# DeltaNet in a hybrid diffusion step: gate factors made one unit ahead, masks moved to VectorE, conditioning rows spread over the unit

**Profiler page.** One profiled execution on the slowest core, in us unless ns is written; L12 is line 12 of the kernel. 1 busy time (PEld: TensorE's weight loads), 2 busy tenths in 40 slices (PEclk: granted clock), 3 DMA queues, 4 the chain that ended last, 5 costly groups with the idle time before them and its releaser, 6 DMA issues.

```text
span 3180.0 us, 51506 instructions
## 1 busy us (share of the span) xinstructions
PE 2834.8 (89%) x21524; PEld 2516.3 (79%) x21524; DVE 1780.5 (56%) x2706; ACT 1319.6 (41%) x1934; POOL 341.3 (11%) x335
## 2 busy tenths in 40 slices
PE   6998897997799999979988979978699999999992
PEld 5996776666799899769977756667699989899992
DVE  2244445666722222352534456676588888888886
ACT  2123222445222122131342224442477777777773
POOL 0002213000200000100012130011100000000002
PEclk9998997899999999979988978999899999999996
DMA  5233221000112221232122110003699999999993
GB/s 211 80 132 131 82 82 41 19 1 1 54 67 73 80 80 64 89 138 76 54 97 107 56 47 13 1 1 134 233 380 353 375 350 364 365 359 376 354 366 122
DMA packets 76517, 477.43 MB, mean 150 GB/s; under 512 B 10224, under 2 KB 13808, under 8 KB 26864
## 3 DMA queue, kind: packets, MB, share of 16 engines
q1 hardware_dynamic: 52672, 316.84, 26.6%
q0 software_dynamic: 23616, 157.30, 13.1%
HBM read 455.49 MB, written 27.53 MB: 152 GB/s over the span
## 4 chain that ended last, share of the span: by engine, by line
PE 76%; DVE 10%; ACT 5%; issue 4%; DMA 3%; POOL 1%; DVEq 0%; SPq 0%; ACTq 0%
PE psum L1283 15%; PE psum L1182 10%; PE psum L832 8%; PE psum L1305 8%; PE psum L1212 4%; PE psum L1143 4%; PE psum L858 3%; PE psum L1090 3%; DMA ring<-in_ada 2%; PE psum L956 2%; PE psum L1048 2%; PE psum L966 2%; ACT stage_rounded L1581 2%; PE psum L979 2%; PE psum L771 1%
## 5 line engine op out<-in xcount | busy, mean ns | idle before, releaser
L1283 PE MATMUL psum<-stage_rounded 128*128 128x256 f32 x3728 | 571.2, 287 | 11.1 <-DVE stage_rounded L1659 4.3
L1283 PEld LDWEIGHTS psum<-stage_rounded 128*128 128x128 f32 x3728 | 512.4, 191 | 28.3 <-DVE ring_rounded L1659 12.0
L1659 DVE TENSOR_TENSOR ring_rounded<-ring,stage_rounded 128x2048 fp32r<-128x2048 f32 (+1 forms) x145 | 319.4, 2217 | 2.4 <-ACT stage_rounded L1581 2.4
L1659 DVE TENSOR_TENSOR stage_rounded<-stage,stage_rounded 128x2048 fp32r<-128x2048 f32 (+1 forms) x144 | 318.1, 2224 | 0.0
L1581 ACT CAST stage_rounded<-ring 128x2048 fp32r<-128x2048 f32 (+1 forms) x145 | 269.4, 1864 | 44.8 <-PE psum L1305 28.7
L1581 ACT CAST stage_rounded<-stage 128x2048 fp32r<-128x2048 f32 (+1 forms) x144 | 268.7, 1870 | 44.2 <-PE psum L1305 28.4
L1305 PE MATMUL psum<-stage_rounded 128*128 128x512 f32 x940 | 252.0, 394 | 0.1
L1476 ACT ACTIVATE stage<-psum,arena 128x640 f32<-128x640 f32 (+1 forms) x180 | 126.4, 706 | 231.0 <-DVE arena L1984 231.0
L1283 PE MATMUL psum<-ring_rounded,stage_rounded 128*128 128x256 f32 x760 | 215.2, 283 | 0.0
L1305 PEld LDWEIGHTS psum<-stage_rounded 128*128 128x128 f32 x940 | 175.1, 188 | 43.0 <-DVE stage_rounded L1659 3.9
L1090 PEld LDWEIGHTS psum<-stage 128*128 128x128 f32 x1008 | 134.0, 203 | 68.2 <-issue 35.4
(11 more groups left out here) (318 smaller groups left out, 5990.6 us busy)
## 6 DMA issues: line engine op xcount, KB each, us to landing
ring<-in_ada SPq DMA_DIRECT2D x48, 1024.0 KB, 5.0
ring<-in_moe_gu SPq DMA_DIRECT2D x48, 1024.0 KB, 7.0
ring<-in_moe_gu POOLq DMA_DIRECT2D x47, 1024.0 KB, 7.3
stage<-in_moe_gu SPq DMA_DIRECT2D x46, 1024.0 KB, 7.8
stage<-in_moe_gu POOLq DMA_DIRECT2D x46, 1024.0 KB, 7.9
ring<-in_unit SPq DMA_DIRECT2D x22, 1024.0 KB, 4.8
stage<-in_moe_down SPq DMA_DIRECT2D x22, 1024.0 KB, 7.6
stage<-in_moe_down POOLq DMA_DIRECT2D x22, 1024.0 KB, 7.8
```

What stands on the lines that cost most here:

```text
L1283: mm = pe.matmul(bank(h % 2, 0, 2 * P), r32(x[:, cols]), w[:, k, :], start=(k == 0 and m == 0), stop=(k == KD - 1 and m == 2))
L1659: v.tensor_tensor(r32(w), w, high(M_HIGH[q % M_HI][:, 0:n]), ALU.subtract).then_inc(v_mlo, 1)
```

**Timings so far.**

| what | before |
|---|---|
| runs (us) | 3182.09, 3181.3, 3187.0; median 3182.09 |
| the profiled execution, first to last instruction (us) | 3180.0 |
| what lies around that span, against the median (us) | 2.1 |
| DeltaNet stretch of layer 0 (us of the span) | 280.07 to 530.59 |
| DeltaNet stretch of layer 1 (us of the span) | 1624.83 to 1876.0 |
| busy: TensorE, VectorE, ScalarE, GpSimd | 89%, 56%, 41%, 11% |
| granted TensorE clock, mean | 0.934 |

**Computes.**

```python
def adaln(cond, w, b):
    m = jax.nn.silu(cond) @ w + b
    return [t[:, None, :] for t in jnp.split(m, 6, axis=-1)]

def gated_delta_chunked(q, k, v, g, beta, s0):
    ...
    gc = jnp.cumsum(g, axis=-1)
    decay = jnp.exp(jnp.where(incl, gc[..., :, None] - gc[..., None, :], -jnp.inf))
    kb = k * beta[..., None]
    a_mat = jnp.where(strict, jnp.einsum('nbhck,nbhsk->nbhcs', kb, k) * decay, 0.0)
    rhs = jnp.concatenate([v * beta[..., None], kb * jnp.exp(gc)[..., None]], axis=-1)
    sol = lax.linalg.triangular_solve(a_mat, rhs, left_side=True, lower=True, unit_diagonal=True)
    value, k_cum = sol[..., :Dv], sol[..., Dv:]
    attn_q = jnp.einsum('nbhck,nbhsk->nbhcs', q, k) * decay
    ...
    def step(S, xs):
        qd, kcd, val, aq, kt, cd = xs
        v_new = val - jnp.einsum('bhck,bhkv->bhcv', kcd, S)
        o = jnp.einsum('bhck,bhkv->bhcv', qd, S) + jnp.einsum('bhcs,bhsv->bhcv', aq, v_new)
        S = S * cd[..., None, None] + jnp.einsum('bhck,bhcv->bhkv', kt, v_new)
        return S, o
```

**Patch.**

- **Gate factors one unit ahead.** The gate rows (`decay_rows`) are made for unit 0 before the loop, for unit n+1 in unit n after level 5 (`ROW_LEVEL = NLEV - 2`), into bank 4d+3. VectorE makes the differences for unit n+1 at the end of level 5; ScalarE makes the decays of direction 0 before its copies of level 6 (loop index m = 5), those of direction 1 after them; GpSimd makes the factors for unit n+1 after its part of unit n. They go to tiles of their own (`FACTORS`), in columns of the attention output that are free during the stretch. `A` and `AQ` are then products of the PSUM products and these factors.
- **Masks on VectorE.** `AS = A * mask` is on VectorE, between the product for `A` and that for `AQ` of the same direction. `XX = I - AS` stays on GpSimd. The transposes of `AS` go to bank 4d+2.
- **Start of a unit.** The products of unit n wait for the addition of the outputs only (`vb - 1`), no longer for the state update.
- **Conditioning spread.** Rows of blocks 0 and 1 stand after the products; columns of block 0 between the transposes of the two directions; rows of block 2 and columns of block 1 after these; rows of block 3 after the first direction's lead product of level 1; columns of block 2 after the second's; columns of block 3 at the end of level 1.
- **GpSimd.** Per unit: value rows and key tails (from unit 1 on each direction behind its end of the previous unit), the two `XX`, then the factors of the next unit. In unit 0 the factors of unit 0 come first.
- **Semaphores.** Those of the gates (`v_z`, `v_g`, `v_gc`, `v_beta`) become one, `v_gates`; the load of the experts' constants counts on `s_const`.

The core of the diff (cut; the renamed waits are left out):

```diff
+        FACTORS = [[HTO[:, (2 * d + c) * D + W_NA + W_DN:][:, 0:4 * P].rearrange("p (h j) -> p h j", h=4) for c in range(2)] for d in range(2)]
...
-        DN_A = 1 + (NLEV - 2) + 1
-
-        DN_G = 6
+        DN_A = (NLEV - 2) + 1
+
+        DN_G = 3
+
+        ROW_LEVEL = NLEV - 2
...
+                def decay_rows(n, d):
+                    t = dn_units[n][d]
+                    for h in range(4):
+                        col = gct[:, gcol[d][t] + h:gcol[d][t] + h + 1]
+                        mm = pe.matmul(bank(4 * d + 3, h * P, (h + 1) * P), col.broadcast_to([P, P]), ident, start=True, stop=True)
+                    mm.then_inc(s_row, 1)
...
-                            pe.wait_ge(v_dn[d], vb)
-                            pe.wait_ge(v_st[d], UNITS_DN * l + n)
+                            pe.wait_ge(v_dn[d], vb - 1)
...
-                        conditioning(*ADA_BLOCKS[n + 1], (3, 7))
-                    for d in range(2):
-                        pe.wait_ge(g_dn[d], gb + 5)
-                        pe.wait_ge(v_dn[d], vb + 3)
-                        for h in range(4):
-                            mm = pe.transpose(bank(4 * d, h * P, (h + 1) * P), AS[:, d, h, :], ident)
-                        mm.then_inc(s_dn[d], 1)
+                    for c in range(2):
+                        pe.wait_ge(v_dec, 2 * (UNITS_DN * l + n) + c + 1)
+                        ada_rows(c)
+                    for d in range(2):
+                        pe.wait_ge(v_dn[d], vb + 2)
+                        for h in range(4):
+                            mm = pe.transpose(bank(4 * d + 2, h * P, (h + 1) * P), AS[:, d, h, :], ident)
+                        mm.then_inc(s_dn[d], 1)
+                        if d == 0:
+                            ada_columns(0)
+                    ada_rows(2)
+                    ada_columns(1)
...
+                            if m == 1:
+                                if d == 0:
+                                    ada_rows(3)
+                                else:
+                                    ada_columns(2)
...
+                        if m == 1:
+                            ada_columns(3)
+                        if m == ROW_LEVEL and more:
+                            for d in range(2):
+                                decay_rows(n + 1, d)
...
+                def decays(n, d):
+                    act.wait_ge(v_dec, 2 * (UNITS_DN * l + n) + d + 1)
+                    link(act.activation(E[:, d], E[:, d], ACT.Abs))
+                    act.activation(E[:, d], E[:, d], ACT.Exp, scale=-1.0).then_inc(a_dec, 1)
+                for d in range(2):
+                    decays(0, d)
                 act.wait_ge(v_x2, mixed_before(l))
                 spread_cond()
...
+                        if m == ROW_LEVEL and n < UNITS_DN - 1:
+                            decays(n + 1, 0)
                         for d in range(2):
                             act.wait_ge(s_dn[d], pb + dn_pe("turn", m))
...
+                    if n < UNITS_DN - 1:
+                        decays(n + 1, 1)
...
+                def differences(n, d):
+                    v.wait_ge(s_row, 2 * (UNITS_DN * l + n) + d + 1)
+                    v.wait_ge(g_dec, 4 * (UNITS_DN * l + n))
+                    v.tensor_tensor(E[:, d], out4(4 * d + 3), wide(dirs(gct, d, dn_units[n][d]), P), ALU.subtract).then_inc(v_dec, 1)
...
+                        def scaled(c):
+                            m4, f4 = (m.rearrange("p (q r) j -> p q r j", r=2) for m in ((A, AQ)[c][:, d], FACTORS[d][c]))
+                            v.wait_ge(g_dec, 4 * (UNITS_DN * l + n) + 2 * d + c + 1)
+                            v.tensor_tensor(m4, products[:, c], f4, ALU.mult).then_inc(v_dn[d], 1)
+                        scaled(0)
+                        v.wait_ge(v_dn[d], vb + 1)
+                        v.tensor_tensor(AS[:, d], A[:, d], first_lev[:, d].unsqueeze(1).broadcast_to([P, 4, P]), ALU.mult).then_inc(v_dn[d], 1)
+                        scaled(1)
...
+                        if m == ROW_LEVEL and n < UNITS_DN - 1:
+                            for d in range(2):
+                                differences(n + 1, d)
...
+                def factors(n, d):
+                    U = UNITS_DN * l + n
+                    bt = b3[:, dn_units[n][d], 4 * d:4 * d + 4]
+                    pool.wait_ge(a_dec, 2 * U + d + 1)
+                    if n:
+                        pool.wait_ge(v_dn[d], DN_V * (U - 1) + 3)
+                    pool.tensor_tensor(FACTORS[d][0], E[:, d], bt.unsqueeze(2).broadcast_to([P, 4, P]), ALU.mult).then_inc(g_dec, 1)
+                    pool.tensor_tensor(FACTORS[d][1], E[:, d], (upper, lower)[d].unsqueeze(1).broadcast_to([P, 4, P]), ALU.mult).then_inc(g_dec, 1)
...
+                    for d in range(2):
+                        last_rows(d)
                     for d in range(2):
                         pool.wait_ge(v_dn[d], vb + 2)
-                        masked(d).then_inc(g_dn[d], 1)
-                        pool.wait_ge(g_dn[d], gb + 5)
                         pool.tensor_tensor(XX[:, d], id4, AS[:, d], ALU.subtract).then_inc(g_dn[d], 1)
+                    if n < UNITS_DN - 1:
+                        for d in range(2):
+                            factors(n + 1, d)
```

More of the change, by code:

```diff
@@ L430, in build @@
         a_dn = [sem(f"act_dn{d}") for d in range(2)]
+        a_dec = sem("act_dn_decays")
         a_exp = sem("act_exp")
@@ L911, in _, with ada_rows, ada_columns @@
                 pe.wait_ge(a_kv, 5 * l + 5)
-                pe.wait_ge(v_gc, 2 * l + 2)
+                pe.wait_ge(v_gates, GATE_STEPS * l + HAS_TAIL)
+                def decay_rows(n, d):
[5 more added lines that the diff above has]
+                for d in range(2):
+                    decay_rows(0, d)
                 for n, tiles in enumerate(dn_units):
                     vb, ab, gb = (c * (UNITS_DN * l + n) for c in (DN_V, DN_A, DN_G))
+                    more = n < UNITS_DN - 1
+                    first_ada = ADA_BLOCKS[n + 1][0] if more else 0
+                    def ada_rows(c):
+                        if more:
+                            rows_of(first_ada + c, (3, 7))
+                    def ada_columns(c):
+                        if more:
+                            columns_of(first_ada + c, (3, 7))
                     for d in range(2):
@@ L1438, in _ @@
                 for n in range(UNITS_DN):
-                    pb, vb = (c * (UNITS_DN * l + n) for c in (DN_PE_N, DN_V))
-                    for d in range(2):
-                        act.wait_ge(v_dn[d], vb + 1)
-                        link(act.activation(E[:, d], E[:, d], ACT.Abs))
-                        act.activation(E[:, d], E[:, d], ACT.Exp, scale=-1.0).then_inc(a_dn[d], 1)
+                    pb = DN_PE_N * (UNITS_DN * l + n)
                     if n < UNITS_DN - 1:
@@ L1883, in _ @@
+                for d in range(2):
+                    differences(0, d)
+                v.wait_ge(s_lev, 16 * (l + 1))
                 for n, tiles in enumerate(dn_units):
                     pb, ab_, gb, vb = (c * (UNITS_DN * l + n) for c in (DN_PE_N, DN_A, DN_G, DN_V))
[L1886 to L1890 removed]
@@ L1892, in _ @@
                     for d in range(2):
+                        products = psum[:, 4 * d * BANK:(4 * d + 2) * BANK].rearrange("p (r c q j) -> p c q r j", r=2, c=2, q=2)
                         v.wait_ge(s_dn[d], pb + 1)
[L1894 to L1901 removed]
+                        def scaled(c):
+                            m4, f4 = (m.rearrange("p (q r) j -> p q r j", r=2) for m in ((A, AQ)[c][:, d], FACTORS[d][c]))
+                            v.wait_ge(g_dec, 4 * (UNITS_DN * l + n) + 2 * d + c + 1)
+                            v.tensor_tensor(m4, products[:, c], f4, ALU.mult).then_inc(v_dn[d], 1)
@@ L2261, in _, with last_rows @@
                 b3 = beta.rearrange("p (t c) -> p t c", t=TILES)
+                def factors(n, d):
[6 more added lines that the diff above has]
+                    pool.tensor_tensor(FACTORS[d][1], E[:, d], (upper, lower)[d].unsqueeze(1).broadcast_to([P, 4, P]), ALU.mult).then_inc(g_dec, 1)
+                for d in range(2):
+                    factors(0, d)
                 for n, tiles in enumerate(dn_units):
-                    pb, ab, vb = (c * (UNITS_DN * l + n) for c in (DN_PE_N, DN_A, DN_V))
-                    gb = DN_G * (UNITS_DN * l + n)
-                    for d in range(2):
+                    vb, gb = (c * (UNITS_DN * l + n) for c in (DN_V, DN_G))
+                    def last_rows(d):
                         t = tiles[d]
                         bt = b3[:, t, 4 * d:4 * d + 4]
-                        pool.wait_ge(a_dn[d], ab + 1)
-                        pool.tensor_tensor(A[:, d], E[:, d], bt.unsqueeze(2).broadcast_to([P, 4, P]), ALU.mult).then_inc(g_dn[d], 1)
-                        pool.tensor_tensor(AQ[:, d], E[:, d], (upper, lower)[d].unsqueeze(1).broadcast_to([P, 4, P]), ALU.mult).then_inc(g_dn[d], 1)
```

(5 more changed lines are left out.)

85 lines of the change are left out of this document (37 added, 48 removed).

**Effect.** New time over old: 0.9821, so faster.

The changed kernel takes 3128.45 us, the median of four runs (3123.86 to 3132.04), against 3184.55 for the kernel before, run beside it. The ratio is 0.9821, with a 95% interval of 0.9808 to 0.9835: 56 us less, where 49 were forecast. The predicted time was 3133 us, in a range of 3112 to 3150.

The account below looks back on a forecast made before the run. TensorE and the DeltaNet units' chain of waits (conditioning loads, GpSimd in unit 4) were taken as the bound. 0.6 + 3 x 4.8 + 9.6 = 24.6 us per layer, 49 in two: 3182 - 49 = 3133 us, range 3112 to 3150.

Parts of the forecast that it names:

- unit 0: First unit of each layer: level 2 5.0 us earlier, less gate rows, clock and masks, a gain of 0.6 us.
- units 1 to 3, at the full clock: Level 2 starts 8.5 us earlier, less 2.2 us of gate rows: 6.3 us gained in each unit.
- clock in units 1 to 3: Clock still falls once per unit and returns after some 4 us: 1.5 us lost, from 1 to 3.6, none if held.
- units 1 to 3, net: Gain of each of these units after the clock term: 4.8 us.
- unit 4: Unit without conditioning: GpSimd's 8.3 us chain leaves the path, level 2 10.1 us earlier, less 0.5 for clock: 9.6 us.
- The front of units 1 to 3: From unit start to level 2: level 2 begins at 344.7 instead of 353.15 in unit 1, 8.5 us earlier.
- wait for the load: Between level 1's first and second lead product: TensorE waits 2.2 us for block four's load, instead of 2.9.
- Gate rows: Between levels 5 and 6, where TensorE has no gap: 1.1 us per direction, 2.2 us paid in full.
- The mask's meeting with GpSimd: Unit 0, VectorE masks against GpSimd factors: each mask costs nothing to 1.9 us; 0.9 us taken for both.
- The rival of the clock that holds: TensorE's shorter load wait and denser work keep the clock up: 6.3 us more per layer, 3120 us; chance 0.15.
- The rival that is slower through the clock: Load wait inside level 1 keeps the clock at half through later levels: 15 us lost per unit, 3235 us; chance 0.03.
- Only unit 4 gains: Blocked masks and a 3.6 us clock cost leave units 1 to 3 nothing; 19 us remain, 3163 us; chance 0.07.

Follow-up runs that it names:

- number 7: Changed kernel with the four gate-row products between levels 5 and 6 issued twice into the same bank: 3129.70 us.
- number 5: Changed kernel with gate rows, differences, decays and factors made at the start of their own unit again: 3137.18 us.
- number 1: Changed kernel with a conditioning block's ring slot in the DeltaNet units freed by the next block's rows instead of its columns: 3100.36 us.
- number 4: Changed kernel with the two masks made on GpSimd again instead of VectorE: 3143.00 us.
- numbers 10 and 11: Changed kernel with ring slots freed by the next block's rows, plus masks on GpSimd (3146.64 us) or conditioning rows together (3145.51 us), one run each.
- number 3: Changed kernel with the conditioning rows and columns together behind the products again instead of spread: 3157.60 us.
- number 6: Changed kernel with a unit's key products waiting for outputs and state update again: 3135.48 us.

**Why the prediction was right, and where it was not.**

Per unit and layer, gains in us of the two layers:

| term | predicted | measured |
|---|---|---|
| unit 0 | 0.6 | 2.0, 2.1 |
| units 1 to 3, at the full clock (42.4 us each) | 6.3 | 7.1 to 8.0 |
| clock in units 1 to 3 | -1.5 | -1.8 (mean of six) |
| units 1 to 3, net | 4.8 | 5.9 (mean of six) |
| unit 4 | 9.6 | 10.8, 10.3 |

The measured clock term compares each unit with the 42.4 us of the undisturbed ones: 1.5, 4.7, 0.2, 0, 0 and 4.2. The sum is 60.4 us of stretches and 56 of the median.

- **The front of units 1 to 3.** Right in order and place. The three-block wait for the load was forecast at 2.2 us and was 1.5 to 2.1, and it stands where it was put, between the two lead products of level 1. Where the clock held, level 2 began 14.2 to 14.5 us after the unit's start instead of the 15.1 forecast: 0.6 to 0.9 of the 0.8 to 1.7 us by which the gain is over the forecast.
- **Gate rows.** Priced at 2.2 us with no cover; 1.89, and number 7 shows that little or nothing hides them. The 1.16 us of the earlier trace rows overlap the next row by more than I took off.
- **The table load.** The sum left one thing out: in unit 0 the exponential now needs its table between level 6's copies (a 1.28 us load), and TensorE waits 0.4 us for it. It is small and once per layer.
- **Unit 0.** The mask's meeting with GpSimd was priced at 0.9 us for two masks and cost 0.56 on VectorE (0.95 and 0.99 instead of 0.69 each). Level 2 starts 18.9 us after the unit's start instead of 23.1, 4.2 earlier, where the forecast had 5.0 and took off 1.3 for the clock and 0.9 for the masks. Less the 1.89 us of gate rows and the 0.4 above, that is the 2 us measured instead of 0.6, the largest relative miss.
- **Unit 4.** Right, as a chain that left GpSimd; number 5 splits it: about 5 of its 10.5 us are the gates made ahead.
- **The clock.** This is the step that was right in its number and wrong in its sense. I took the front gain from rows of before and then charged the clock 1.5 us per unit as a loss. The windows show that it was a source: some 18 of the 60.4 us, by the estimate above. A unit in which the clock falls as far as before takes 46.6 to 47.1 us and gains 3.1 to 3.8; the other 4 us come only where it holds. I expected one fall per unit with a return after some 4 us, though the rows of before have a mean clock of 0.90 over 49.9 us, which is 10 us at half clock per unit. After the change three of the six units had no fall that counts, two a long one and one a short one: by their mean clocks (0.96, 0.89, 1.00 and 1.00, 1.00, 0.89) 3.5, 10.4 and 10.3 us at half clock, and none in the others. No unit did what was forecast, apart from the short one, and the mean is 4.0: that the forecast time came out well here is in part luck. For the rest it came out since both views give the same sum.

The rival of the clock that holds was half true: it held in half of units 1 to 3. In number 1 it held in all six, at 3100 us, with the load wait down to under 0.5 us as well. The rival that is slower through the clock did not come: the longest low stretches were no longer than before, but it named the right mechanism, as number 4 shows. "Only unit 4 gains" fell with masks at 0.69 us in units 1 to 4.

Shown, by parts, each taken away with the others in place: spread 29 us, masks on VectorE 15, gates ahead 9, early start about 7. The last two stand on unit lengths more than on medians, whose runs overlap with the change's. They add up to 60, near the 56 of the whole, but that isn't a sum of independent parts, as numbers 10 and 11 show. Of the added busy time in numbers 3 to 6 (17, 21, 5 and 5 us) the first two are clock. In number 5 TensorE was busy at the low clock for 31.8 us, less than the 39.2 of the change, so its 5 us are the order of the products; in number 6, with 43.4, about 2 of the 5 are clock. What stays open is why the clock falls in one unit and not in its twin.

**What to carry to other kernels.**

When a stretch of identical work has several lengths in one profile, compare TensorE's busy time for equal counts of matmuls first, beside the mean granted clock. For the same order of products it splits the gain into clock and waiting; where the order differs, part of it is order (here some 7 of 25 us). The lengths at a clock of 1.00 give the price of a small edit that the total hides. Look for the last wait inside the densest work, not for the longest: here 1.5 to 2 us for a load cost as much again through the clock, and freeing a ring slot behind its last read, instead of behind the product that depends on it, was worth half of the whole change (28 us for five lines). An engine moved off a chain has to be judged in the unit where its queue is fullest, which was the first one and not the typical one.

**What the runs showed of the hardware.**

- **The fall of the clock does not follow the length of the wait.** Load waits of 1.45 and 1.61 us in the changed kernel were followed by rows at the low clock, others of 1.93 and 1.71 were not. TensorE's timeline in unit 3 of layer 0 and units 2 and 3 of layer 1 (1.07 us is the length of the rows at the full clock):

```profile
430.34 1.07 PE L778 MATMUL psum<-ring,stage 128*32 128x256 f32 x16 [1.93 <-DMA ring<-in_ada]
...
1699.27 1.07 PE L778 MATMUL psum<-ring,stage 128*32 128x256 f32 x16 [1.71 <-DMA ring<-in_ada]
...
1741.53 1.53 PE L778 MATMUL psum<-ring,stage 128*32 128x256 f32 x16 [1.61 <-DMA ring<-in_ada]
```

  That may be why numbers 5 to 7, which keep the load wait or put a mask wait in its place, spread over 14 to 17 us from run to run, where the release in the DeltaNet units spreads over 5. Against it: the change itself keeps the load wait and spreads over 8, number 3 over 3. The link isn't shown.
- **A mask on VectorE and a factor on GpSimd hold each other up by somewhat less than their overlap.** VectorE's timeline, then GpSimd's, in unit 0 of layer 0:

```profile
287.32 0.95 DVE L1958 TENSOR_TENSOR stage<-stage 128x512 f32<-128x512 f32 x1
```

```profile
287.65 1.53 POOL L2331 TENSOR_TENSOR input<-stage,arena 128x512 f32<-128x512 f32 x1
```

  The mask takes 0.95 us instead of 0.69 while an earlier factor (286.42 to 287.73) ends, and the next factor, started inside the mask, 1.53 instead of 1.04. The Trainium skill, SBUF — State Buffer, section Who interferes with whom, lets the later of the two wait until the first is done. The trace agrees in kind: the mask overlaps the earlier factor by 0.41 us and is 0.26 longer, the factor overlaps the mask by 0.62 and is 0.49 longer. So the price stayed under what was left of the other instruction (0.63 and 0.79 of it), far from a whole one, which is why two masks cost little here.
